# Outputs of a diagonal recurrence as 32-column products in the layout of the Gelu, with the pooling mixer's windows restated

## The chip, the cores and the metric

The kernel runs on one NeuronCore of a Trainium2 chip. The metric is the device time of one execution in microseconds. The kernel is written without a scheduler: each engine has its own list of instructions in program order, and semaphores connect the lists. TensorE (PE) multiplies, with weight loads in a row of their own (PEld); VectorE (DVE), ScalarE (ACT) and GpSimd (POOL) work element by element; SyncE (SP) issues most loads.

## The reference, cut to what matters

One inference step of two layers over 280 tokens (16 meta tokens and 256 prompt tokens, 272 in all, and 8 samples with a state each). The change lies in layer 0, whose mixer has two halves:

```python
u = rmsnorm(h, norm_mix) @ w_in            # 1024 -> 512 pool + 512 ssm
# pooling mixer: windows 2, 4, 8, 16 over time, one for each 128 channels
d = mean(last w rows of u_a) - u_a
y_a = concat(d_g @ w_pool[g]) * pool_scale
# S5 mixer: 32 groups, 16 inputs and 64 complex states each
h_t = lam * h_(t-1) + B u_t
y = Re(C h) + d_skip * u_b
z = gelu(y)
y_b = z * sigmoid(z @ w_glu + b_glu)
h = h + concat(y_a, y_b) @ w_out
```

A dense SwiGLU follows, and layer 1 with gated linear attention and eight experts.

## The kernel before

**Layout.** Features lie on the 128 partitions, tokens in the columns. The recurrence is computed four steps at a time (`STEP = 4`): the 272 prompt tokens are 68 chunks, and with the 8 samples there are `VW` = 76 columns. Two of the 32 groups make one pair `j` of 32 channels, 16 pairs (`ST`) in four groups b of four. `uS` holds the four steps of a chunk stacked on the partitions, 32 channels for each.

**Per group b.** `chunk_input` multiplies `wV` with `uS` and gives the chunk's contribution to the state (8 products for a group, `v_done`). DVE then runs `turn_in`, `scan` and `turn_back` (complex rotation, a real scan, rotation back) and signals `h_ready`. `outputs(b)` forms for each pair a sum of three products with 128 weight columns, which are four steps times 32 channels: `toep` (the influence within a chunk, from `uS`) and twice `cP` (real and imaginary part, from `hP`). So the output has a step's 32 channels on 32 partitions and the pairs next to each other in the columns. z needs it the other way: pair jj of the group on partitions 32 jj, the steps among the tokens. `outputs_gelu` therefore runs 16 activations of 32 x 68 and 4 of 32 x 8 for a group. All products here are fp32, which the trace shows as two passes (each a weight load and a matmul) for a product.

**Tables.** `toep` has two makers: ScalarE's `place_products` writes the parts off its diagonal, DVE's `skip_weights` the diagonal with the skip weights, between groups 0 and 1. Both wait for `k_done` (the products `step_product`), and `outputs(0)` for both.

**Behind the groups.** DVE forms the sample states (`hs_ready`) and then `windows()`: the pooling sums by doubling, and for each of four channel groups the mean less u, `d_ready`. TensorE runs the GLU product (k, the group of z, is the outer loop, four output tiles stay in the banks of pairs 0 and 1), the four pool products, and the output projection, `dense(DENSE_OUT + m, ...)`, eight tiles of eight products, which first waits for `pool_out` 4 and `gated` 4. ScalarE runs the four sigmoids and then the four scaled copies of the pool products; DVE multiplies z by the sigmoids (`gated`). The squares of the next norm, the hi and lo split of x, and the first weights of the FFN start from the projection's tiles.

**Order.** All of it is the hand-written order of the lists. `pairs[2]` has two banks, so `outputs(b)` waits for the Gelus of group b - 2. Elsewhere `bank_free` says which signal frees a bank for a dense product.

Of the kernel before, what the change touches and what calls it, by code (L numbers as in the profile page):

```python
# [9 lines left out]
ALU = mybir.AluOpType  # L10
# [67 lines left out]
DENSE_GLU, DENSE_POOL, DENSE_OUT, DENSE_DOWN, DENSE_IN_O, DENSE_OUT_O = 8, 12, 16, 24, 32, 56  # L78
# [23 lines left out]
def build(nc, xT_d, vecs_d, cst_d, sel_d, s5p_d, h0_d, bcmp_d, ccmp_d, cblk_d, past_d, wpool_d, main_d,  # L102
# [3 lines left out]
    with ctx:  # L106
# [485 lines left out]
        def _(act):  # L592
# [90 lines left out]
            def outputs_gelu(b):  # L683
                act.wait_ge(y_done, b + 1)
                y = pairs[2][:, b % 2, 0:4 * VW].rearrange("p (j m) -> p j m", j=4)
                for jj in range(4):
                    to = z[32 * jj:32 * jj + 32, b, :]
                    steps = to[:, 0:NPROMPT].rearrange("p (m o) -> p o m", o=STEP)
                    for o in range(STEP):
                        nc.scalar.activation(steps[:, o, :], y[32 * o:32 * o + 32, jj, NSAMP:VW], ACT.Gelu_apprx_tanh)  # L690
                    last = nc.scalar.activation(to[:, NPROMPT:T], y[0:32, jj, 0:NSAMP], ACT.Gelu_apprx_tanh)
                last.then_inc(z_ready, 1)
# [15 lines left out]
            copy_input_weights(3)  # L708
            stack_steps(3)
            place_products()  # L710
# [4 lines left out]
            for b in range(4):  # L715
                outputs_gelu(b)
            for m in range(4):
# [5 lines left out]
            for g in range(4):  # L723
                act.wait_ge(dense_done, DENSE_POOL + g + 1)
                nc.scalar.activation(ycat[:, g, :], banks[g % 2][:, 0:T], ACT.Copy,
                                     scale=vecs[:, V_PSCALE + g:V_PSCALE + g + 1]).then_inc(pool_out, 1)
# [259 lines left out]
        def _(dve):  # L986
# [184 lines left out]
            def windows():  # L1171
# [6 lines left out]
                        scr[:, 4 * NPROMPT:4 * NPROMPT + 3 * L].rearrange("p (g t) -> p g t", g=3)]  # L1178
                for g in range(NG):
# [6 lines left out]
                    link(v.tensor_scalar(ycat[:, g, 0:NPROMPT], new[:, 0, 16:], 1.0 / (2 * w), None, ALU.mult))  # L1186
                    link(v.tensor_tensor(ycat[:, g, 0:16], new[:, 0, 16:32], cnt[:, g, :], ALU.mult))
                    link(v.tensor_tensor(ycat[:, g, 0:NPROMPT], ycat[:, g, 0:NPROMPT], upad[:, g, 16:],
                                         ALU.subtract))
# [51 lines left out]
            for b in range(4):  # L1241
# [3 lines left out]
                if b == 0:  # L1245
                    skip_weights()
# [1157 lines left out]
```

## Time and profile before

| | us |
|---|---|
| Median of three runs | 859.04 |
| Lowest and highest run | 858.96, 860.01 |
| Profiled execution | 858.73 |
| Its span, first to last instruction | 856.9 |

| Engine | Busy us | Share of the span |
|---|---|---|
| PE | 825.3 | 96% |
| PEld (weight loads) | 748.4 | 87% |
| DVE | 498.2 | 58% |
| ACT | 444.8 | 52% |
| POOL | 239.4 | 28% |

Times in the trace count from the span's start. The stretch of the recurrence and of what follows it up to the output projection is 60 to 104 us. A matmul's shown duration includes the time in which the next ones already run, so the price of one in a row of many is the distance of starts, not the mean duration. A busy TensorE may run at half its clock; the granted clock stands beside each stretch (1.00 is 2.4 GHz, 0.50 is 1.2 GHz).

### The profile page before, as it was taken

The numbers are of one execution on the slowest core, as the hardware profiler recorded it, in microseconds if no ns is written. First come the engines' busy times: TensorE is split into PE (matmuls) and PEld (weight loads), VectorE is DVE, ScalarE is ACT, GpSimd is POOL, SyncE is SP. The second block draws the span as 40 slices with busy tenths as digits, with TensorE's granted clock in tenths as the row PEclk, the third lists the DMA queues.
The fourth block names the chain that finished last, engine by engine and source line by source line (L and its number), as shares of the span: only waits on it lengthen the run. The fifth ranks groups of instructions, "written<-read, shape, count | busy, mean of one in ns | idle before, by whom it ended". The sixth has DMA issues, their size and how long they took to land.

```text
span 856.9 us, 12639 instructions
## 1 busy us (share of the span) xinstructions
PE 825.3 (96%) x5143; PEld 748.4 (87%) x5143; DVE 498.2 (58%) x786; ACT 444.8 (52%) x652; POOL 239.4 (28%) x104
## 2 busy tenths in 40 slices
PE   7898999999999999999989999999999999999996
PEld 5797789999999999999987878779888988988975
DVE  6989533222222111257563654578799698788985
ACT  4657725343434443465523233356677478577663
POOL 4000025776875974969620000000000000000000
PEclk9997799999999999999999999999999999999999
DMA  9519026435535635545476003288799789879801
GB/s 368 130 50 63 8 98 252 148 127 175 200 140 177 216 99 197 190 157 208 160 244 240 1 27 120 107 319 308 256 348 338 264 296 352 300 255 356 291 1 52
DMA packets 39755, 163.62 MB, mean 191 GB/s; under 512 B 12616, under 2 KB 13912, under 8 KB 32144
## 3 DMA queue, kind: packets, MB, share of 16 engines
q1 hardware_dynamic: 31184, 152.19, 49.8%
q0 software_dynamic: 2528, 9.06, 2.9%
q10 hardware_dynamic: 5984, 1.54, 2.4%
q8 instruction: 42, 0.69, 0.4%
q14 instruction: 17, 0.14, 0.1%
HBM read 156.56 MB, written 6.22 MB: 190 GB/s over the span
## 4 chain that ended last, share of the span: by engine, by line
PE 62%; POOL 14%; issue 12%; DVE 9%; ACT 3%; POOLq 0%; DVEq 0%; ACTq 0%
POOL w_lo L557 14%; PE pair L1696 6%; PE pair L2117 6%; PE pair L2112 5%; PE pair L2113 5%; PE pair L1664 4%; PE pair L1666 4%; PE pair L1665 4%; PE pair L2158 3%; PE pair L2162 3%; PE pair L2159 3%; DVE m_lo L1028 2%; PE pair L2095 2%; PE pair L2178 2%; PE pair L1953 2%
## 5 line engine op out<-in xcount | busy, mean ns | idle before, releaser
L557 POOL TENSOR_TENSOR w_lo<-ring,w_hi 128x2048 fp32r<-128x2048 f32 (+1 forms) x72 | 218.7, 3063 | 113.9 <-ACT w_hi L735 113.9
L1028 DVE TENSOR_TENSOR m_lo<-ring,m_hi 128x1792 fp32r<-128x1792 f32 (+1 forms) x120 | 195.3, 1649 | 37.4 <-ACT m_hi L864 35.9
L864 ACT CAST m_hi<-ring 128x1792 fp32r<-128x1792 f32 (+1 forms) x120 | 166.2, 1396 | 75.1 <-PE pair L2117 56.0
L1664 PE MATMUL pair<-x_hi,w_hi 128*128 128x280 f32 x544 | 159.8, 294 | 1.3 <-POOL w_lo L557 1.2
L1666 PE MATMUL pair<-x_hi,w_lo 128*128 128x280 f32 x544 | 158.2, 291 | 0.0
L1665 PE MATMUL pair<-x_lo,w_hi 128*128 128x280 f32 x544 | 158.2, 291 | 0.0
L735 ACT CAST w_hi<-ring 128x2048 fp32r<-128x2048 f32 x45 | 85.8, 1907 | 63.3 <-PE pair L1666 63.3
L1664 PEld LDWEIGHTS pair<-x_hi,w_hi 128*128 128x128 f32 x544 | 102.3, 188 | 2.7 <-issue 0.9
L1665 PEld LDWEIGHTS pair<-x_lo,w_hi 128*128 128x128 f32 x544 | 102.2, 188 | 0.1
L1666 PEld LDWEIGHTS pair<-x_hi,w_lo 128*128 128x128 f32 x544 | 102.0, 187 | 0.0
L2112 PE MATMUL pair<-m_hi,xg_hi 128*128 128x448 f32 x256 | 95.2, 372 | 0.9 <-ACT xg_lo L899 0.9
L2113 PE MATMUL pair<-m_hi,xg_lo 128*128 128x448 f32 x256 | 93.8, 366 | 0.0
L1696 PE MATMUL pair<-work,ring 128*128 128x280 f32 (+1 forms) x256 | 62.8, 401 | 2.7 <-DVE work L1410 2.1
L2117 PE MATMUL pair<-m_lo,xg_hi 128*128 128x448 f32 x256 | 65.0, 370 | 0.3
L1696 PEld LDWEIGHTS pair<-work,ring 128*128 128x128 f32 x256 | 49.1, 194 | 13.5 <-issue 2.5
L1273 DVE TENSOR_TENSOR work<-pair,rstd 128x280 f32<-128x280 f32 x22 | 9.9, 450 | 76.7 <-PE pair L1666 76.7
L2117 PEld LDWEIGHTS pair<-m_lo,xg_hi 128*128 128x128 f32 x256 | 47.4, 188 | 6.9 <-DVE m_lo L1028 2.9
L1664 PE MATMUL pair<-h_hi,w_hi 128*128 128x280 f32 x176 | 52.5, 298 | 0.6 <-POOL w_lo L557 0.6
L2112 PEld LDWEIGHTS pair<-m_hi,xg_hi 128*128 128x128 f32 x256 | 48.1, 188 | 5.6 <-ACT xg_lo L899 1.1
L2113 PEld LDWEIGHTS pair<-m_hi,xg_lo 128*128 128x128 f32 x256 | 48.1, 188 | 3.8
L1666 PE MATMUL pair<-h_hi,w_lo 128*128 128x280 f32 x176 | 51.3, 291 | 0.0
L1665 PE MATMUL pair<-h_lo,w_hi 128*128 128x280 f32 x176 | 51.2, 291 | 0.0
(367 smaller groups left out, 1378.5 us busy)
## 6 DMA issues: line engine op xcount, KB each, us to landing
ring<-in_main SPq DMA_DIRECT2D x58, 1024.0 KB, 4.9
ring<-in_up SPq DMA_DIRECT2D x64, 896.0 KB, 5.2
ring<-in_down SPq DMA_DIRECT2D x56, 512.0 KB, 5.1
work<-in_sgla POOLq DMA_DIRECT2D x8, 512.0 KB, 5.3
out_glas<-work POOLq DMA_DIRECT2D x8, 512.0 KB, 3.9
xT<-in_xT SPq DMA_DIRECT2D x1, 1120.0 KB, 5.3
out_yT<-xn ACTq DMA_DIRECT2D x4, 132.0 KB, 1.8
out_yT<-xn SPq DMA_DIRECT2D x4, 132.0 KB, 1.8
```

The costliest lines, as they stand in the source:

```text
L557: last = nc.gpsimd.tensor_tensor(w_lo[i % 3][:, t, :], ring[:, i % RAW, :].rearrange("p (t m) -> p t m", m=P)[:, t, :], w_hi[i % 3][:, t, ...
L735: nc.scalar.copy(w_hi[i % 3][:, :, :], ring[:, i % RAW, :].rearrange("p (t m) -> p t m", m=P)).then_inc(w_hi_ready, 1)
L864: nc.scalar.copy(m_hi[n % NHI][:, 0:size], ringf[:, at_:at_ + size]).then_inc(hi_ready, 1)
L1028: v.tensor_tensor(m_lo[:, at_:at_ + size], ringf[:, at_:at_ + size], m_hi[n % NHI][:, 0:size].bitcast(F32), ALU.subtract).then_inc(lo_read ...
L1664: mm(out, wh, hi, start=start, stop=False)
L1665: mm(out, wh, lo, start=False, stop=False)
L1666: return mm(out, wl, hi, start=False, stop=stop)
L1696: last = mm(banks[d % 2][:, c0:T], slot(n)[:, (tile + k) % UT, :], rhs[:, k, c0:], start=(k == 0), stop=(k == kc - 1))
L2112: mm(pairs[x][:, u, 0:HW], xg_hi[:, k, c], w, start=(k == 0), stop=False)
L2113: mm(pairs[x][:, u, 0:HW], xg_lo[:, k, c], w, start=False, stop=False)
L2117: return mm(pairs[x][:, u, 0:HW], xg_hi[:, k, c], m_lo[:, first:first + HW], start=False, stop=(k == DC - 1))
L2158: mm(pairs[2][:, u, :], hG_hi[:, f, :], w, start=(f == 0), stop=False)
```

## The change

**Recurrence outputs.** `outputs(b)` forms each step o and pair jj by itself, with 32 weight columns, into partitions 32 jj and columns o VW: 4 steps x 4 pairs x 3 parts, 48 products with 76 moving columns where 12 were. The 16 `toep` products of a group stand before the wait for `h_ready`, the 32 `cP` products behind it. A group's Gelu is one activation over 128 x 272 and one over 128 x 8. The chunk inputs of groups 2 and 3 have their moving columns twice over (152 for 76); the second copy is overwritten or unused.

**Tables.** `skip_weights` stands before group 0 on DVE, `place_products` before `stack_steps(3)` on ScalarE.

**Windows.** `windows()` stands before the sample states. The sums over the samples' past are taken first, for all four channel groups; each group then has a product for the 16 first tokens, a fused multiply and subtract over the other 256, one over the samples, and a subtraction for the 16.

**What is put together.** The pool products stand between k = 2 and k = 3 of the GLU, and their copies before the sigmoids. The first tile of the projection waits for the gates one by one, ahead of each of its products 4 to 7.

```diff
-DENSE_GLU, DENSE_POOL, DENSE_OUT, DENSE_DOWN, DENSE_IN_O, DENSE_OUT_O = 8, 12, 16, 24, 32, 56
+DENSE_POOL, DENSE_GLU, DENSE_OUT, DENSE_DOWN, DENSE_IN_O, DENSE_OUT_O = 8, 12, 16, 24, 32, 56
...
             def outputs_gelu(b):
                 act.wait_ge(y_done, b + 1)
-                y = pairs[2][:, b % 2, 0:4 * VW].rearrange("p (j m) -> p j m", j=4)
-                for jj in range(4):
-                    to = z[32 * jj:32 * jj + 32, b, :]
-                    steps = to[:, 0:NPROMPT].rearrange("p (m o) -> p o m", o=STEP)
-                    for o in range(STEP):
-                        nc.scalar.activation(steps[:, o, :], y[32 * o:32 * o + 32, jj, NSAMP:VW], ACT.Gelu_apprx_tanh)
-                    last = nc.scalar.activation(to[:, NPROMPT:T], y[0:32, jj, 0:NSAMP], ACT.Gelu_apprx_tanh)
-                last.then_inc(z_ready, 1)
+                y = pairs[2][:, b % 2, 0:STEP * VW].rearrange("p (o m) -> p o m", o=STEP)
+                nc.scalar.activation(z[:, b, 0:NPROMPT].rearrange("p (m o) -> p o m", o=STEP), y[:, :, NSAMP:VW],
+                                     ACT.Gelu_apprx_tanh)
+                nc.scalar.activation(z[:, b, NPROMPT:T], y[:, 0, 0:NSAMP], ACT.Gelu_apprx_tanh).then_inc(z_ready, 1)
...
+            place_products()
             stack_steps(3)
-            place_products()
...
-                    link(v.tensor_scalar(ycat[:, g, 0:NPROMPT], new[:, 0, 16:], 1.0 / (2 * w), None, ALU.mult))
-                    link(v.tensor_tensor(ycat[:, g, 0:16], new[:, 0, 16:32], cnt[:, g, :], ALU.mult))
-                    link(v.tensor_tensor(ycat[:, g, 0:NPROMPT], ycat[:, g, 0:NPROMPT], upad[:, g, 16:],
-                                         ALU.subtract))
-                    link(v.tensor_reduce(t4[:, 0:NSAMP], pbuf[:, g, :, 16 - 2 * w:], AX.X, ALU.add))
-                    v.scalar_tensor_tensor(ycat[:, g, NPROMPT:T], t4[:, 0:NSAMP], 1.0 / (2 * w), pbuf[:, g, :, PAST],
-                                           ALU.mult, ALU.subtract).then_inc(d_ready, 1)
+                    v.tensor_tensor(heads[:, g], new[:, 0, 16:32], cnt[:, g, :], ALU.mult)
+                    v.scalar_tensor_tensor(ycat[:, g, 16:NPROMPT], new[:, 0, 32:], 1.0 / (2 * w), upad[:, g, 32:],
+                                           ALU.mult, ALU.subtract)
+                    link(v.scalar_tensor_tensor(ycat[:, g, NPROMPT:T], means[:, g], 1.0 / (2 * w), pbuf[:, g, :, PAST],
+                                                ALU.mult, ALU.subtract))
+                    v.tensor_tensor(ycat[:, g, 0:16], heads[:, g], upad[:, g, 16:32], ALU.subtract).then_inc(d_ready, 1)
...
+            skip_weights()
             for b in range(4):
                 turn_in(b)
                 scan(b)
                 turn_back(b)
-                if b == 0:
-                    skip_weights()
-
+
+            windows()
             dve.wait_ge(h_ready, 4)
...
-                last = mm(pairs[b % 2][:, x, jj * VW:(jj + 1) * VW], wV[:, j, x, :], uS[:, j, NSAMP:],
-                          start=True, stop=True)
+                r = 2 if b >= 2 else 1
+                last = mm(pairs[b % 2][:, x, jj * VW:(jj + r) * VW].rearrange("p (r m) -> p r m", r=r), wV[:, j, x, :],
+                          bc(uS[:, j, NSAMP:].unsqueeze(1), [P, r, VW]), start=True, stop=True)
...
-                pe.wait_ge(h_ready, b + 1)
-                for jj in range(4):
+                def step_outputs(jj, o, part):
                     j = 4 * b + jj
-                    out = pairs[2][:, b % 2, jj * VW:(jj + 1) * VW]
-                    mm(out, toep[:, j, :], uS[:, j, 0:VW], start=True, stop=False)
-                    for x in range(2):
-                        last = mm(out, cP[:, j, x].rearrange("p d c -> p (d c)"), hP[:, x, j, 0:VW],
-                                  start=False, stop=(x == 1))
+                    out = pairs[2][32 * jj:32 * jj + 32, b % 2, o * VW:(o + 1) * VW]
+                    if part == 0:
+                        return mm(out, toep[:, j, 32 * o:32 * o + 32], uS[:, j, 0:VW], start=(o == 0), stop=False)
+                    return mm(out, cP[:, j, part - 1, o, :], hP[:, part - 1, j, 0:VW], start=False,
+                              stop=(part == 2 and o == STEP - 1))
+
+                for part in range(3):
+                    if part == 1:
+                        pe.wait_ge(h_ready, b + 1)
+                    for o in range(STEP):
+                        for jj in range(4):
+                            last = step_outputs(jj, o, part)
                 last.then_inc(y_done, 1)
...
+            def gate_part(k):
+                if 3 <= k < DC - 1:
+                    pe.wait_ge(gated, k - 2)
+
             for m in range(DC):
                 if m == 0:
                     pe.wait_ge(pool_out, 4)
-                    pe.wait_ge(gated, 4)
-                dense(DENSE_OUT + m, W_OUT_E, DC * m, DC, ycat)
+                dense(DENSE_OUT + m, W_OUT_E, DC * m, DC, ycat, between=None if m else gate_part)
```

TensorE before, from the last chunk inputs of group 2 on: `pair<-work` at line 1771 is the `toep` product, line 1773 the two `cP` products, line 1751 the chunk inputs. The four pairs of a group stand one behind the other.

```order
L1751 MATMUL pair<-work,ring 128x76 x9
L1771 MATMUL pair<-work 128x76
L1773 MATMUL pair<-work,ring 128x76 x2
L1771 MATMUL pair<-work 128x76
L1773 MATMUL pair<-work,ring 128x76 x2
L1771 MATMUL pair<-work 128x76
L1773 MATMUL pair<-work,ring 128x76 x2
L1771 MATMUL pair<-work 128x76
L1773 MATMUL pair<-work,ring 128x76 x2
L1751 MATMUL pair<-work,ring 128x76 x8
```

TensorE after, from the same place to the output projection (line 1772 is the `toep` product, 1773 the `cP` products, 1829 the GLU, 1822 the pool products, 1696 the projection):

```order
L1752 MATMUL pair<-work,ring 128x152 x8
L1772 MATMUL pair<-work 32x76 x16
L1773 MATMUL pair<-work,ring 32x76 x32
L1752 MATMUL pair<-work,ring 128x152 x8
L1772 MATMUL pair<-work 32x76 x16
L1773 MATMUL pair<-work,ring 32x76 x32
L1772 MATMUL pair<-work 32x76 x16
L1773 MATMUL pair<-work,ring 32x76 x32
L1772 MATMUL pair<-work 32x76 x16
L1773 MATMUL pair<-work,ring 32x76 x32
L1829 MATMUL pair<-work,ring 128x280 x12
L1822 MATMUL pair<-work 128x280 x4
```

A group is now 16 products ahead of `h_ready` and 32 behind it, and four of the GLU's 16 products stand behind the pool products.

DVE after, at the start of group 0 (line 1137 and 1138 end the table `cP`, 1198 to 1207 are the skip weights, 1218 to 1223 `turn_in`):

```order
L1137 TENSOR_TENSOR ring<-sq 64x4x16x16
L1138 TENSOR_TENSOR ring<-work 64x4x16x16
L1198 TENSOR_TENSOR sq<-cst,work 32x512
L1205 TENSOR_TENSOR work<-pair,sq 32x16x32
L1207 COPY work<-work 32x16x32 x3
L1218 COPY work<-pair 128x2x32
L1219 TENSOR_TENSOR sq<-pair,work 128x544
```

The skip weights stood behind line 1239 of group 0, the end of its `turn_back`.

## Rows read from the trace of the kernel before

**Rows 1.** The page, second part: granted TensorE clock in 40 slices of the span

```profile
PEclk9997799999999999999999999999999999999999
```

**Rows 2.** Stretches: from:to and length, busy time and count by engine, then granted clock

```profile
74.60:86.00 11.40, 10.22 (x48) 9.83 (x47) 11.09 (x22) 7.63 (x31) 0.00 (x0) 0.50 0.95 10
86.00:91.20 5.20, 5.15 (x24) 5.18 (x25) 4.92 (x16) 4.86 (x19) 1.24 (x2) 0.50 0.09 28
91.20:95.10 3.90, 3.90 (x11) 2.86 (x11) 3.59 (x11) 3.49 (x14) 0.00 (x0) 0.50 0.00 0
95.10:100.70 5.60, 5.60 (x25) 4.54 (x24) 2.54 (x10) 4.02 (x11) 0.00 (x0) 1.00 0.00 0
```

**Rows 3.** Timeline of DVE: start, us, instruction, shape, count, idle time before and its releaser

```profile
56.60 1.22 DVE L1142 TENSOR_TENSOR ring<-work 64x1024 f32<-64x1024 f32 x1
59.67 0.23 DVE L1218 COPY work<-pair 128x64 f32<-128x64 f32 x1 [1.85 <-PE pair L1751]
...
65.61 0.67 DVE L1198 TENSOR_TENSOR sq<-cst,work 32x512 f32<-32x512 f32 x1
...
68.34 0.23 DVE L1218 COPY work<-pair 128x64 f32<-128x64 f32 x1
...
85.47 0.44 DVE L1239 TENSOR_TENSOR work<-sq 128x272 f32<-128x272 f32 x1
...
88.03 1.35 DVE L1184 TENSOR_TENSOR xn<-work 128x1148 f32<-128x1148 f32 x1
...
97.09 0.17 DVE L1191 SCALAR_TENSOR_TENSOR work<-work 128x8 f32<-128x8 f32 x1
```

**Rows 4.** Timeline of PE, the same columns; a count is of passes

```profile
64.76 2.13 PE L1751 MATMUL pair<-work,ring 128*128 128x76 f32 x18
68.37 0.45 PE L1771 MATMUL pair<-work 128*128 128x76 f32 x2 [1.48 <-DVE work L1207]
...
74.31 0.45 PE L1771 MATMUL pair<-work 128*128 128x76 f32 x2 [1.25 <-DVE work L1239]
...
86.05 0.68 PE L1771 MATMUL pair<-work 128*128 128x76 f32 x2 [0.45 <-DVE work L1239]
...
91.22 9.68 PE L1813 MATMUL pair<-work,ring 128*128 128x280 f32 x32
100.74 1.11 PE L1821 MATMUL pair<-work 128*128 128x280 f32 x4
102.09 1.18 PE L1821 MATMUL pair<-work 128*128 128x280 f32 x4 [0.25 <-ACT work L725]
103.86 7.81 PE L1696 MATMUL pair<-work,ring 128*128 128x280 f32 x32 [0.58 <-ACT work L725]
...
111.98 3.94 PE L1696 MATMUL pair<-work,ring 128*128 128x280 f32 x16
115.75 0.64 PE L1824 MATMUL pair<-work,cst 128*128 128x280 f32 x2
```

**Rows 5.** Timeline of ACT, the same columns

```profile
64.05 3.52 ACT L679 COPY work<-pair 32x512 f32<-32x512 f32 x6
...
91.46 1.18 ACT L690 ACTIVATE work<-pair 32x68 f32<-32x68 f32 x4 [0.40 <-PE pair L1773]
...
96.74 0.17 ACT L691 ACTIVATE work<-pair 32x8 f32<-32x8 f32 x1
96.92 1.28 ACT L721 ACT_TABLE_LOAD   x1
```

**Rows 6.** Timeline of PE at the attention scores, cut behind 3, 4 and 32 passes

```profile
452.46 0.40 PE L1953 MATMUL pair<-work 128*34 128x68 f32 x3
...
452.46 0.48 PE L1953 MATMUL pair<-work 128*34 128x68 f32 x4
...
452.29 3.69 PE L1953 MATMUL pair<-work 128*17 128x34 f32 x32
```

**Rows 7.** The page, fifth part: weight loads of the fp32 dense products

```profile
L1696 PEld LDWEIGHTS pair<-work,ring 128*128 128x128 f32 x256 | 49.1, 194 | 13.5 <-issue 2.5
```

More of the change, by code:

```diff
@@ L716, in _ @@
                 outputs_gelu(b)
+            for g in range(4):
+                act.wait_ge(dense_done, DENSE_POOL + g + 1)
+                nc.scalar.activation(ycat[:, g, :], banks[g % 2][:, 0:T], ACT.Copy,
+                                     scale=vecs[:, V_PSCALE + g:V_PSCALE + g + 1]).then_inc(pool_out, 1)
             for m in range(4):
@@ L722, in _ @@
                                      bias=vecs[:, V_BGLU + m:V_BGLU + m + 1]).then_inc(sig_ready, 1)
[L723 to L726, printed above, removed]
             act.wait_ge(pool_states, 2 * 16)
@@ L1178, in windows @@
                         scr[:, 4 * NPROMPT:4 * NPROMPT + 3 * L].rearrange("p (g t) -> p g t", g=3)]
+                means = scr[:, 512:512 + NG * NSAMP].rearrange("p (g b) -> p g b", g=NG)
+                heads = scr[:, 576:576 + NG * 16].rearrange("p (g t) -> p g t", g=NG)
+                for g in range(NG):
+                    last = v.tensor_reduce(means[:, g], pbuf[:, g, :, 16 - (2 << g):], AX.X, ALU.add)
+                link(last)
                 for g in range(NG):
@@ L1260, in _ @@
             v.tensor_tensor(hS[:, 1], q[2], buS[:, 1], ALU.add).then_inc(hs_ready, 1)
-            dve.wait_ge(hs_ready, 1)
-            windows()
             dve.wait_ge(pool_states, 2 * 16)
@@ L1671, in bank_free @@
                     return
-                if d < DENSE_GLU:
+                if d < DENSE_POOL:
                     pe.wait_ge(u_copied, d - 1)
@@ L1675, in bank_free @@
                     pe.wait_ge(u_copied, 8)
+                elif d < DENSE_GLU:
+                    pe.wait_ge(pool_out, d - DENSE_POOL - 1)
                 elif d < DENSE_OUT + 2:
-                    pe.wait_ge(pool_out, d - DENSE_POOL - 1)
+                    pe.wait_ge(pool_out, d - DENSE_OUT + 3)
                 elif d < DENSE_DOWN + 2:
@@ L1809, in _, with pool_products @@
             pe.wait_ge(v_used, 4)
+            def pool_products():
+                pe.wait_ge(late_loaded, 4 * 16)
+                for g in range(4):
+                    pe.wait_ge(d_ready, g + 1)
+                    bank_free(DENSE_POOL + g)
+                    mm(banks[g % 2][:, 0:T], wpool[:, g, :], ycat[:, g, :], start=True, stop=True).then_inc(dense_done, 1)
             for k in range(4):
+                if k == 3:
+                    pool_products()
                 pe.wait_ge(z_ready, k + 1)
@@ L1816, in _ @@
                         last.then_inc(dense_done, 1)
-            pe.wait_ge(late_loaded, 4 * 16)
-            for g in range(4):
-                pe.wait_ge(d_ready, g + 1)
-                bank_free(DENSE_POOL + g)
-                mm(banks[g % 2][:, 0:T], wpool[:, g, :], ycat[:, g, :], start=True, stop=True).then_inc(dense_done, 1)
             def add_square(i, k):
```

## The prediction

> **What bounds the kernel now.** I read the granted clock along the page first, then the stretch that the change touches (60 to 104 us) engine by engine: four stretches with their clock, the DVE timeline, the PE timeline, the ACT timeline. The clock stands at 1.00 nearly everywhere and dips to 7 tenths early on (the fourth and fifth slice of 40, 64 to 107 us) [rows 1], and the stretches place the dip: from 74.6 to about 95 us TensorE has 0.50, that is 1.2 GHz, although it is busy for 10.2 of 11.4 us [rows 2]. Before it fell, TensorE had stood idle for 1.48 and 1.25 us within six microseconds [rows 4].
>
> On DVE the chain of four groups runs without a gap from 59.67 to 85.91 (85.47 + 0.44), the last `h_ready`. In its middle stand the skip weights, 65.61 to 68.34, 2.7 us [rows 3]. Behind it `windows` takes 88.03 to 97.26. From `h_ready` 4 on, TensorE is the bound and never waits for ScalarE until the pool products: `outputs(3)` 86.05 to 91.22 (24 passes of an fp32 product in 5.2 us, 0.215 us each, at half clock), the 32 passes of the GLU 91.22 to 100.74 (9.5 us, of which the first 3.9 at 0.50), the pool products and the wait for their copies to 103.86, where the output projection begins [rows 2, 4]. The Gelus of group 3 end at 96.91, but the GLU's passes for k = 0 to 2 were not done then: 100.74 less the 8 passes of k = 3 at 0.236 us is 98.85. So **ScalarE's time for Gelu, four times 5.4 us, is already hidden** behind a slow TensorE [rows 4, 5]. What follows 103.86 (projection, squares, split of the first FFN weights) starts from signals of the projection, so a shift of its start should move the end by the same amount. I take the start of the projection, T = 103.86, as the mark.
>
> **DVE.** The skip weights go ahead of the loop. DVE idles from 57.82 to 59.67 for the first chunk input [rows 3]; `k_done` is older. So 2.70 us of them fill 1.85 us of idle time and delay the first turn by 0.85 to 0.9 us, and the 2.73 us in the middle vanish: `h_ready` 4 comes at 85.91 - 1.85 = 84.05. The new `windows` stands ahead of the sample states, with one large operation fewer for each group of channels and the same four small sums, taken first; I price it at no more than its old 9.2 us [rows 3]. It then ends by 93.3 at the latest, and TensorE comes to the last pool product at about 94 at the earliest (below), so it costs nothing; each microsecond beyond would count. The sample states, 2.1 us behind it, end by 95.5, before the first gate is due.
>
> **ScalarE.** `place_products` moves ahead of `stack_steps(3)`: 3.5 us [rows 5] into a stretch in which ScalarE waits, and `toep_ready` comes before the 64.05 at which these copies begin now. This frees TensorE at 68.37, where it idled until the last copy of the skip weights at 68.31. Gelu goes from 20 activations a group to 2. The old one takes 0.29 us for 68 columns of 32 rows and 1.18 for four [rows 5]; the new one has the same 272 columns over 128 rows, so I bound it by 0.45 and 1.2 us. On the path lies nothing of either. The table load (1.28 us) for the sigmoid now follows the pool copies, during k = 3 of the GLU. The first sigmoid's start to the last gate takes some 2.6 us (four activations and multiplications in turn), so with a pool copy and the load the last gate falls about 4.5 us behind the last pool product; TensorE asks for it after 8 + 14 passes of 0.236 us, 5.2 us. Hidden, with 0.7 us to spare.
>
> **TensorE, the disputed part.** Each group had 12 products (24 passes) with 128 weight columns and 76 moving ones; it has 48 (96 passes) with 32 weight columns. 32 of these passes (the `toep` ones) can run ahead of `h_ready`, 64 cannot. No row of the trace shows four products in four column strips, so I bound a pass. A pass with 280 moving columns takes 3.77 us / 16 = 0.236 us [rows 4], 0.84 ns a column, so 76 columns stream in **64 ns**. The score products bear this out for narrow weights: the third and the fourth of their passes, with 51 weight and 102 moving columns, end 0.08 us apart [rows 6], where 102 columns would make 0.086. The weight load no longer decides at 32 columns. The top bound is a pass of the widths of today, 18 in 2.13 us [rows 4], 112 ns. The low bound is a quarter of 64, 16 ns, if four strips run side by side entirely. I take **32 ns**: the four products of a step go to four strips, but the two passes of one product share a strip, so that at best the last pass of one lies beside the first of the next. That is half of 64 (and, between ends far apart, nearer to it than to 112). At half clock it is 64 ns.
>
> On the first point the Trainium skill speaks against the change: its page TensorE: Matmul & The Clock Gate (Part 3: Packing small matmuls) has weight loads overlap running matmuls only if the row groups differ, and here all products use all rows. The projection shows the contrary, since passes follow each 0.236 us although the mean load lasts 194 ns [rows 4, 7]; by the rule a small pass would be some 27 + 64 ns and T near 114. The same part states that matmuls in different column groups run concurrently, 2.38 times for three of them; by that figure a pass would be 27 ns and T 0.3 us earlier at full clock. No row here shows that overlap.
>
> **The sum.** After `h_ready` 4 come 64 passes, the GLU's 32, and the pool products. These take 2.3 us (100.74 to the end of the second pair, 102.09 + 0.95) and no longer the wait of 0.58 us for the last copy, as k = 3 of the GLU lies behind them [rows 4]. What clock? With passes of 32 ns TensorE would finish group 1 at about 75, then wait some 2 us for `h_ready` 3 (78.1) and 2.7 us for `h_ready` 4. Today the clock fell after idle stretches of 1.48 and 1.25 us [rows 4]. So I expect it to fall again, and to rise a few microseconds into the GLU as now:
> T = 84.05 + 64 x 0.064 (4.1) + 0.1 + 9.5 + 2.3 = **100.05**, 3.8 us earlier. The wider products of groups 2 and 3 (152 columns for 76) cost 0.25 us each where nobody waits.
> The profiled execution took 858.73 us around a span of 856.9, 0.3 below the median of 859.04. So 858.73 - 3.8 = 854.9, and as a median 855.2.
>
> **Rivals.**
> 1. The overlap holds and the clock stays at 2.4 GHz. For it: TensorE has work from 67 to 75 without a gap, with the wider moving side. Against it: the two idle stretches. T = 84.05 + 2.1 + 0.1 + 32 x 0.236 (7.55) + 2.3 = 96.1, that is 7.8 us: 851.2.
> 2. No overlap, full clock: TensorE becomes the bound from 67 us on, as it works 384 passes. T = 67.0 + 2.05 + 384p + 7.55 + 2.3 = 78.9 + 384p, at 64 ns 103.5: 858.7, no difference.
> 3. Slower: the same queue of passes, dearer than 64 ns. The 32 score passes took 3.69 us, 0.11 us each with 17 to 68 weight columns [rows 6], and half clock doubles 64 ns to 127. At 112 ns T = 121.9, 18 us later: 877. The point where it decides is 65 ns a pass (78.9 + 384 x 0.065 = 103.86); DVE stays the bound below about 46.
> 4. The change does little of what it says: the pieces of `windows` or the pool copies become late, or DVE's 1.85 us are lost. 3.8 - 1.85 leaves 2.0: 857.1.
>
> **How the numbers follow.** Main case 0.42 (855.2), rival 1 0.25 (851.2), rival 2 0.13 (858.7), rival 3 0.15 (861 to 880), rival 4 0.05. About 0.2% (1.7 us) can be told from no change. Faster: 0.42 + 0.25 + 0.03 = 0.70; same 0.14; slower 0.16. The range runs from 850.5 (rival 1 with a pass of 20 ns) to 859.5 (rival 2 with half a microsecond of drains), leaving rival 3 out.
>
> **What would show it.** In the profile after: the products of line 1773 start on the mean every 32 ns (full) or 64 ns (half clock), 64 of them after the last `h_ready`; this comes near 84.0; DVE has no gap before it; skip weights end near 60.5; the output projection starts at 100, and all later stretches are as long as now. A spacing over 65 ns, or an `h_ready` that waits for TensorE's chunk inputs, would make the forecast wrong on the slow side; a granted clock of 1.00 from 74 to 90 us on the fast side.

## Result, and the profile after

The kernel after took 854.47 us as the median of eight runs (850.37 to 857.74), beside 858.97 for the kernel before in as many (857.29 to 860.90). The ratio is 0.9946, with a 95% interval of 0.9923 to 0.9969: faster by about 4.6 us, where 3.8 were forecast. The profiled execution took 854.1 us around a span of 852.3. The output projection begins at T = 99.02 (before 103.86 [rows 4]; forecast 100.05), and from there to the end of the span it is 753.3 us, before 753.0 (856.9 - 103.86). So in this pair of profiles all of the gain lies ahead of the mark.

The PE timeline of the kernel after, from the first narrow products on (start, us, instruction, shape, count of passes, idle time before and what ended it):

```profile
68.08 0.73 PE L1772 MATMUL pair<-work 128*32 128x76 f32 x32
68.64 1.25 PE L1773 MATMUL pair<-work,ring 128*32 128x76 f32 x64
69.82 2.33 PE L1752 MATMUL pair<-work,ring 128*128 128x152 f32 x16
72.08 0.73 PE L1772 MATMUL pair<-work 128*32 128x76 f32 x32
72.63 0.56 PE L1773 MATMUL pair<-work,ring 128*32 128x76 f32 x21
77.04 1.61 PE L1773 MATMUL pair<-work,ring 128*32 128x76 f32 x42 [3.84 <-issue]
...
81.77 1.00 PE L1773 MATMUL pair<-work,ring 128*32 128x76 f32 x11 [0.42 <-issue]
84.61 0.59 PE L1773 MATMUL pair<-work,ring 128*32 128x76 f32 x10 [1.84 <-issue]
...
86.02 2.35 PE L1773 MATMUL pair<-work,ring 128*32 128x76 f32 x61
88.30 6.66 PE L1829 MATMUL pair<-work,ring 128*128 128x280 f32 x24
94.80 1.11 PE L1822 MATMUL pair<-work 128*128 128x280 f32 x4
96.11 1.18 PE L1822 MATMUL pair<-work 128*128 128x280 f32 x4 [0.20 <-ACT work L715]
97.13 2.05 PE L1829 MATMUL pair<-work,ring 128*128 128x280 f32 x8
99.02 7.24 PE L1696 MATMUL pair<-work,ring 128*128 128x280 f32 x30
```

Two things are to be seen. The first group's 96 passes start within 1.74 us (68.08 to 69.82), 18 ns each: four strips of columns run side by side almost entirely, and a narrow pass costs little more than half of what I took. And from group 1 on TensorE stands still in front of passes that wait for no data: "issue" is idle time for which the profile shows no releaser. The longest of these gaps is 3.84 us, and what it delays is passed on: `outputs(2)`, whose `h_ready` came at 78.07, is done only at about 85.0. `outputs(3)` therefore begins its first 32 passes at 84.88, behind `h_ready` 4, and reaches the GLU at 88.30.

DVE in the same execution, the skip weights and the last turn back, then `windows`:

```profile
59.16 1.28 DVE L1207 COPY work<-work 32x512 f32<-32x512 f32 x3
...
83.45 0.44 DVE L1239 TENSOR_TENSOR work<-sq 128x272 f32<-128x272 f32 x1
83.81 0.57 DVE L1178 TENSOR_REDUCE sq<-work 128x8 f32<-128x16 f32 x4
...
91.00 0.18 DVE L1249 COPY work<-work 128x32 f32<-128x32 f32 x1
```

The skip weights end at 60.44 (59.16 + 1.28), `h_ready` 4 comes at 83.89 (85.91 before [rows 3]), and `windows` runs 83.81 to 91.07.

The clock, as stretches of the kernel after (from:to, length, busy time and count by engine, granted clock, DMA share, GB/s):

```profile
74.00:78.00 4.00, 0.96 (x32) 0.96 (x36) 3.90 (x9) 0.00 (x0) 0.00 (x0) 0.77 1.94 18
78.00:82.00 4.00, 3.15 (x98) 2.52 (x87) 3.90 (x9) 0.69 (x2) 0.00 (x0) 0.80 1.13 14
82.00:86.00 4.00, 2.05 (x54) 1.69 (x57) 3.90 (x11) 0.63 (x2) 0.00 (x0) 0.62 0.18 2
86.00:90.00 4.00, 4.00 (x75) 3.42 (x68) 3.83 (x14) 0.72 (x4) 0.00 (x0) 0.52 0.02 4
90.00:94.00 4.00, 4.00 (x19) 3.22 (x18) 2.89 (x14) 0.00 (x0) 0.66 (x1) 1.00 0.00 0
```

It fell, as before, and is at 1.2 GHz for nearly all of `outputs(3)` and the start of the GLU. It fell in two shorter pieces (76.2 to 79.6, 83.0 to 89.8) and rose again sooner than before [rows 2].

The mark, 4.84 us earlier, splits by the starts of the timelines: `h_ready` 4 gives 2.02 (85.91 to 83.89); from there to the GLU 0.90 (5.31 to 4.41); the GLU's 32 passes 1.1 (9.52 to 8.4); the pool products and their copies 0.8 (3.12 to 2.33, 94.80 to 97.13).

ScalarE, the Gelus of the last group and the activations behind them:

```profile
88.41 0.66 ACT L686 ACTIVATE work<-pair 128x272 f32<-128x272 f32 x1 [2.36 <-PE pair L1773]
...
97.84 1.28 ACT L721 ACT_TABLE_LOAD   x1
...
100.28 0.88 ACT L721 ACTIVATE work<-pair,vecs 128x280 f32<-128x280 f32 x2 [0.26 <-DVE work L1264]
```

A group's Gelu is now 0.7 us instead of 5.4. The last sigmoid ends at 101.16, the output projection runs from 99.02 without a wait: load and gates are hidden, as forecast.

### The profile page after: what moved, and what is told of

The parts are those of the page before. It is cut to its first block, busy times and chain, and to the rows that moved or that the text cites. A ratio compares the mean times of both kernels' runs of the same rounds, so it can differ in the third digit from the quotient of the medians.

```text
span 852.3 us, 13139 instructions
## 1 busy us (share of the span) xinstructions
PE 817.8 (96%) x5431; PEld 740.3 (87%) x5431; DVE 496.0 (58%) x786; ACT 426.4 (50%) x580; POOL 239.3 (28%) x104
## 4 chain that ended last, share of the span: by engine, by line
PE 58%; POOL 15%; issue 11%; DVE 10%; ACT 4%; DMA 2%; POOLq 0%; SPq 0%; DVEq 0%; ACTq 0%
POOL w_lo L557 15%; PE pair L1696 6%; PE pair L2131 6%; PE pair L2126 5%; PE pair L2127 5%; PE pair L1662 4%; PE pair L1663 4%; PE pair L1664 4%; PE pair L2172 3%; PE pair L2176 3%; PE pair L2173 3%; DVE m_lo L1024 2%; PE pair L2109 2%; PE pair L2192 2%; PE pair L1967 2%
```

## What holds TensorE up: late instructions, or a rate?

The gaps of "issue" were in no step of the prediction. Two theories: A, the instructions of TensorE come late, because their loads share the DMA engines with something; B, narrow products use up instructions faster than they can arrive, whatever else the DMAs carry, so gaps come wherever 96 passes stand in a row. For A speaks what the DMA queues did from 60 to 90 us. Kernel after (queue, kind: packets, MB, share of 16 engines; then an issue, KB, us to landing):

```profile
q10 hardware_dynamic: 4640, 0.28, 67.6%
q8 instruction: 3, 0.05, 0.8%
...
out_pools<-work ACTq DMA_DIRECT2D x1, 240.0 KB, 20.0
```

The pool states go out of `upad` and `pbuf` in 4640 packets, nearly all of 60 bytes, 0.28 MB that keep the engines busy for two thirds of 30 us, while blocks of instructions have to pass.

**Staged.** ScalarE first copies the states into two dense tiles (`pstage`, `sstage`), and the DMAs read these.

```diff
+            nc.scalar.copy(pstage, upad[:, :, 16 + NPROMPT - PAST:])
+            link(nc.scalar.copy(sstage, pbuf[:, :, :, 1:]))
-            act.dma_start(poolp_d, upad[:, :, 16 + NPROMPT - PAST:])...
-            act.dma_start(pools_d, pbuf[:, :, :, 1:])...
+            act.dma_start(poolp_d, pstage).then_inc(pool_states, 16)
+            act.dma_start(pools_d, sstage).then_inc(pool_states, 16)
```

> The changed kernel, with the pooling states first copied by ScalarE into a contiguous tile, so that they leave in 256 packets of 240 and 1920 bytes instead of 4608 of 60. Theory A (late instructions): the gaps in TensorE's rows of products at 73 to 77 and 80 to 85 us, which the profile calls issue, come from instruction loads that wait behind these small packets. Then the gaps (7 us in all) shrink below 0.5 us, the outputs of group 3 end at 85 to 86 instead of 88.3, the output projection starts at 95.6 to 97.3 instead of 99.0, and the time is 1.7 to 3.4 us below that of the changed kernel, 851 to 853. Theory B (rate): the narrow products use up instructions faster than they can arrive, whatever else the DMAs carry. Then the gaps stay above 4 us, the projection starts at 99 and the time is as after the change, 854.5.

The same two views of this kernel, the queues and then the PE timeline:

```profile
q10 hardware_dynamic: 288, 0.28, 2.7%
q8 instruction: 4, 0.07, 0.9%
```

```profile
72.72 1.27 PE L1777 MATMUL pair<-work,ring 128*32 128x76 f32 x64 [0.60 <-DVE work L1243]
...
78.54 2.17 PE L1777 MATMUL pair<-work,ring 128*32 128x76 f32 x64 [4.02 <-DVE work L1243]
...
84.36 1.28 PE L1777 MATMUL pair<-work,ring 128*32 128x76 f32 x64 [2.63 <-DVE work L1243]
85.57 7.57 PE L1833 MATMUL pair<-work,ring 128*128 128x280 f32 x24
```

The same bytes in 288 packets, the same passes as short as before, and every gap is now a wait for `h_ready` on DVE. The last 64 passes begin right behind `h_ready` 4 (84.31) and end in 1.2 us. T = 97.19. B falls, since the rate of issue is that of the kernel after. T lies where theory A had put it, but the time does not: it is 856.17 us in six runs, where 851 to 853 were expected. On this chip the kernel before took 860.27, so the ratio is 0.9938 (0.9914 to 0.9962), which can't be told from that of after.

**Few states.** The DMAs of the pool states are cut to a small part, with nothing else added. The kernel then leaves most of these states out of its output; it serves only to place the cause.

```diff
-            act.dma_start(poolp_d, upad[:, :, 16 + NPROMPT - PAST:])...
-            act.dma_start(pools_d, pbuf[:, :, :, 1:])...
+            act.dma_start(poolp_d[:, 0:1, :], upad[:, 0:1, 16 + NPROMPT - PAST:])...
+            act.dma_start(pools_d[:, 0:1, 0:1, :], pbuf[:, 0:1, 0:1, 1:])...
```

> The changed kernel that leaves out most of the pooling states: it writes only channel group 0 of the prompt's and channel group 0 of the first sample's, 256 packets of 60 bytes. Theory A: as in the staged one, no gap over 0.5 us, projection from 95.6 to 97.3. Theory B: gaps above 4 us in all, projection at 99.

T = 97.16 with `h_ready` 4 at 84.27, the same as staged to a few hundredths, again without a gap of "issue"; 856.17 us in one run. So it is the packets, and not what the copies of the staged kernel shift.

**After, again.** The kernel after, unchanged, beside others on one chip.

> The changed kernel once more, unaltered, so that it can be compared with the others on this chip. In the first profile after the change 15.1 us passed from the last h_ready (83.9) to the start of the output projection (99.0), and 753.3 from there to the end. If the later stretches are what makes runs of one kernel differ, the first number stays within 1 us and the second is about 753 or about 757, as it was in three of the four runs that followed. Theory A (late instructions behind the small packets) expects gaps called issue again in the rows of products at 73 to 85 us, at other places by some chance.

Its PE timeline:

```profile
73.12 0.59 PE L1773 MATMUL pair<-work,ring 128*32 128x76 f32 x21 [0.61 <-DVE work L1239]
75.32 1.04 PE L1773 MATMUL pair<-work,ring 128*32 128x76 f32 x42 [1.61 <-issue]
...
85.64 0.59 PE L1773 MATMUL pair<-work,ring 128*32 128x76 f32 x10 [4.21 <-issue]
```

The gaps come back in the same places: behind the 21st of these passes of group 1, and ahead of the last 10 of group 2, as in the first profile. Their lengths do not (1.61 and 4.21 us here, 3.84 and 1.84 there). That they would come at other places was expected, and is not so. A fixed place in the list of instructions and a length by chance is what a block of instructions on its way would make. Of the six profiles with narrow products and the small packets all have the gap behind the 21st pass, and all but the same strip have the other too; the four profiles with narrow products and without the packets have neither.

What is late in it is less clear. The view of the DMA queues over the first gap of the first profile of after, 72.1 to 79.7 us, has no packet of an instruction queue at all:

```profile
q10 hardware_dynamic: 1960, 0.12, 181.1%
```

In the staged kernel the same stretch of time has one of each instruction queue. So the gap is not the time of a block on its way as these queues show it: TensorE stands still while only the small packets move, and the next block starts 2.7 us after it has gone on (77.04). That the packets cause the gap is shown; that an instruction load is what they delay is argued from "issue" and the fixed place.

T = 99.43, 14.7 us behind `h_ready` 4; time 856.11, ratio 0.9958 (0.9941 to 0.9975).

**Before, staged.** The same staging in the kernel before.

> The kernel before the change with the pooling states staged as 256 larger packets. It issues 96 passes a stretch of 24 us where the changed one issues 384, and shows no gap called issue in its rows of products; so by theory A nothing changes: 17.9 us from the last h_ready to the projection. If the small packets also slow the engines' reads or the clock, it is over 1 us shorter.

T = 103.94 and 858.72 us in one run, beside a median of 859.4 for before: nothing. The kernel before has the same 4640 packets, but its group has 24 passes where the new one has 96, and its timeline shows no "issue" there [rows 4]. In these runs the cost of the packets comes only with the short passes.

## What the narrow products are worth

**Same strip.** The four steps of a strip follow each other, so neighbouring products share a strip. Nothing else differs.

```diff
-                    for o in range(STEP):
-                        for jj in range(4):
+                    for jj in range(4):
+                        for o in range(STEP):
```

> The changed kernel with the pairs in the outer loop and the steps in the inner one: the same 48 products of a group, but four in a row go to the same 32-column strip. If the 16 ns of a pass come from passes side by side in different strips, a pass now takes about 64 ns at 2.4 GHz, TensorE becomes the bound from 67 us on, the projection starts at 103 or later and the time is 858 to 866. If narrow weights alone make a pass cheap, it stays at 16 ns and the time at 854.5.

Its PE timeline, group 0, the longest gap, and the end of group 3:

```profile
69.07 2.55 PE L1773 MATMUL pair<-work,ring 128*32 128x76 f32 x61
71.55 2.33 PE L1752 MATMUL pair<-work,ring 128*128 128x152 f32 x16
...
81.37 2.91 PE L1773 MATMUL pair<-work,ring 128*32 128x76 f32 x40 [5.28 <-issue]
...
89.77 2.55 PE L1773 MATMUL pair<-work,ring 128*32 128x76 f32 x61
92.25 5.93 PE L1829 MATMUL pair<-work,ring 128*128 128x280 f32 x24
```

61 passes from 69.07 to 71.55 are 41 ns each, against 18: alternating the strips is worth a factor of 2.2. The Trainium skill's page TensorE: Matmul & The Clock Gate (Part 3: Packing small matmuls) has 2.38 times for three column groups, with 512 moving columns; four with 76 gave 2.2 here. T = 102.23 and 859.16 us, 0.9992 (0.9974 to 1.0009): the whole gain is gone. But 41 ns is also well below the 64 that I priced a serial pass at.

Not all of this loss is the price of a pass. The profile also has the longest gap of all, 5.28 us, and the clock at half behind it:

```profile
82.00:86.00 4.00, 4.00 (x66) 4.00 (x65) 3.90 (x10) 0.67 (x2) 0.00 (x0) 0.50 0.31 6
```

From the end of the gap at 81.37 on TensorE works without a break up to the pool products, and never waits for `h_ready` again. An estimate from 41 and 18 ns: the 64 passes behind `h_ready` 4 take 1.5 us more (2.6 for 1.2), and the 96 of a group 3.9 us, still less than the 5.8 from one `h_ready` to the next on DVE. So without gap and half clock the overlap alone would be worth some 1.5 us at the mark. Same strip with dense states, which would show it, was not run.

**Wide outputs.** The changed kernel with the old products and the old 20 activations a group; the `toep` products stand behind the wait for `h_ready` again. Everything else of the change stays.

```diff
-                    out = pairs[2][32 * jj:32 * jj + 32, b % 2, o * VW:(o + 1) * VW]
+                    out = pairs[2][:, b % 2, jj * VW:(jj + 1) * VW]
...
+                    mm(out, toep[:, j, :], uS[:, j, 0:VW], start=True, stop=False)
```

> The changed kernel with the outputs and the Gelus as before the change (12 products with 128 weight columns and 20 activations a group); the rest of the change stays. By the sum of the prediction the skip weights give 1.85 us and the wait for the last pool copy 0.6 to 0.8, so the projection starts near 101.3 and the time is 856.4 or so, half of the whole gain; the narrow outputs bring the other 2 us. If all of the gain is theirs, the time is 859.0; if none is, 854.5.

```profile
84.75 0.68 PE L1776 MATMUL pair<-work 128*128 128x76 f32 x2 [0.76 <-DVE work L1243]
...
89.92 7.36 PE L1827 MATMUL pair<-work,ring 128*128 128x280 f32 x24
```

The packets are there, the gaps of "issue" are not. T = 101.34 (`h_ready` 4 at 84.61, so 16.7 behind it), as expected; the time, 858.98, 0.9983 (0.9962 to 1.0004), is above the 856.4 expected. The narrow products with their gaps take 15.1 and 14.7 behind `h_ready` 4, without gaps 12.9: the new outputs are worth 1.6 to 2.0 us at the mark as the change has them, and 3.8 with dense states. That is the worth of width and order together. 8 of the 24 old passes behind `h_ready` 4 are `toep` passes, and at 0.215 us each (24 in the 5.17 us from 84.75 to 89.92) they make 1.7 us that moving them ahead of the wait might have saved without any narrow product. This was not run.

## The other parts of the change

**Narrow inputs.** The chunk inputs of groups 2 and 3 stay at 76 moving columns.

```diff
-r = 2 if b >= 2 else 1
+r = 1
```

> The changed kernel with 76 moving columns in the chunk inputs of groups 2 and 3 instead of 152. If the wider ones keep the clock up, it falls one stretch earlier, at 72 to 75 us instead of 76; since DVE is the bound there, the projection would start at most 1 us later and the time stays within 0.2% of the changed kernel. If they are of no use, TensorE is 0.5 us shorter in total where nobody waits: no change either. A projection that starts more than 2 us later would say that the clock of group 1 decides more than I think.

T = 97.83, 13.8 behind `h_ready` 4, and 854.76 us, 0.9946 (0.9925 to 0.9967). The clock fell somewhat sooner (73.8 us, 76.2 in after), but no loss can be seen in one profile and ten runs. The wider products were not needed.

**Skip weights in the middle.** They stand behind the first group again.

```diff
-            skip_weights()
             for b in range(4):
                 ...
                 turn_back(b)
+                if b == 0:
+                    skip_weights()
```

> The changed kernel with the skip weights back between groups 0 and 1 on DVE. The prediction's step: h_ready 4 comes 1.85 us later (2.73 us in the middle against 0.88 at the start), 85.8 instead of 83.9, and the projection as much later, 856.3. TensorE's toep products of group 0 wait until 68.3 again. If TensorE rather than DVE sets the end of the groups (because of its gaps), h_ready moves but the projection by less than 1 us, 855.

```profile
79.47 1.60 PE L1774 MATMUL pair<-work,ring 128*32 128x76 f32 x42 [4.60 <-issue]
...
86.52 2.17 PE L1774 MATMUL pair<-work,ring 128*32 128x76 f32 x61
...
98.60 5.59 PE L1697 MATMUL pair<-work,ring 128*128 128x280 f32 x23
```

`h_ready` 4 came at 85.87, 2.0 us later than in after, and yet T = 98.60 is no later. The gaps had kept TensorE at group 2 until about 85.4 anyway (its last 10 passes start at 85.11 here, at 84.61 in after), and 32 passes of group 3 that need no `h_ready` come next, so what DVE gained found nobody ready. Time 855.51, 0.9957 (0.9940 to 0.9973). The 1.85 us of DVE, a term of the forecast, are real on DVE and swallowed in this kernel. What they are worth with dense states, where TensorE does wait for `h_ready` 4, was not run.

**Old tail.** The end of the mixer in its old order: all of the GLU and its sigmoids, then the pool products and their copies, then the projection, which waits for all four gates.

```diff
-DENSE_POOL, DENSE_GLU, DENSE_OUT, ... = 8, 12, ...
+DENSE_GLU, DENSE_POOL, DENSE_OUT, ... = 8, 12, ...
...
-                if k == 3:
-                    pool_products()
...
+            pool_products()
```

> The changed kernel with the old end: the pool products behind all of the GLU, their copies behind the sigmoids, and the projection waits for all four gates. By the prediction the wait for the last copy, 0.58 us, comes back between the last pool product and the projection, and with the sigmoids ahead of the copies up to 0.2 more; the stretch from the GLU's end through the pool products is 3.1 us and not 2.3. Rival: the gates become late, since the GLU no longer leaves ScalarE time for them behind the copies: then the wait is over 1.5 us.

```profile
87.86 0.59 PE L1771 MATMUL pair<-work,ring 128*32 128x76 f32 x10 [3.68 <-issue]
...
99.77 1.11 PE L1820 MATMUL pair<-work 128*128 128x280 f32 x4
...
102.89 3.33 PE L1694 MATMUL pair<-work,ring 128*128 128x280 f32 x13 [0.58 <-ACT work L721]
```

The wait of 0.58 us ahead of the projection is back to the hundredth [rows 4], and the pool products with their copies take 3.12 us against 2.33. This part of the change is worth 0.8 us at the mark. T = 102.89 owes the rest to a gap of 3.68 us that came late enough (in front of 87.86) to hold `outputs(3)`. The time, 860.98 (1.0006, 0.9986 to 1.0026), is 5 us over the kernel after again, more than those 0.8. The gaps add up to 8.7 us in this profile, against 5.8 in after, again (`waits`, 66 to 92 us); whether longer gaps make up the rest in most runs, one profile can't tell.

## Is the rest of it the clock?

With the gaps gone, the 64 passes behind `h_ready` 4 run at full clock, but the start of the GLU does not. Of the staged kernel:

```profile
85.60:88.80 3.20, 3.20 (x11) 2.42 (x8) 3.06 (x11) 0.67 (x2) 0.00 (x0) 0.50 0.02 5
```

Ahead of it TensorE had waited 4.0 and 2.6 us for DVE. **Staged and warm** fills these two waits with four products of 512 columns each, whose results nobody reads:

```diff
                     if part == 1:
+                        if b >= 2:
+                            pe.wait_ge(u_copied, 8)
+                            for _ in range(4):
+                                mm(banks[0], ident, work[:, 3264:3264 + 512], start=True, stop=True)
                         pe.wait_ge(h_ready, b + 1)
```

> The staged kernel (pooling states leave in 256 larger packets) with four products of no use, 512 moving columns each, before the wait for h_ready in groups 2 and 3, where TensorE waits 4.0 and 2.6 us. Theory W (idle TensorE loses the clock): it stays at 2.4 GHz through groups 2 and 3, the 64 last passes take 1.1 us instead of 1.2 to 2.2, the first three quarters of the GLU 5.7 us instead of 7.4, and the projection starts 11.1 us behind h_ready instead of 12.9 (staged). Time 1.8 us below the staged kernel and 3 to 4 us below the changed one. Rival: small products lower the clock, not the idleness: then the useless ones run at half clock, 1.7 us each, delay group 3 by 3 us or more, and nothing is gained.

PE timeline, then a stretch, as above:

```profile
84.13 1.27 PE L1777 MATMUL pair<-work,ring 128*32 128x76 f32 x64 [0.38 <-DVE work L1243]
85.34 5.93 PE L1837 MATMUL pair<-work,ring 128*128 128x280 f32 x24
...
95.32 7.71 PE L1700 MATMUL pair<-work,ring 128*128 128x280 f32 x32
```

```profile
82.00:86.00 4.00, 3.62 (x72) 2.11 (x71) 3.90 (x10) 0.54 (x2) 0.00 (x0) 1.00 0.02 4
```

The clock stays at 1.00 from 60 to 100 us, so it was the waits that had lowered it and not the short passes, which are the same here. `h_ready` 4 is not delayed (84.08), the GLU's first 24 passes take 5.76 us, 0.24 each, and T = 95.32, 11.24 us behind `h_ready` 4. Yet the time is 855.37 us, 0.9949 (0.9922 to 0.9976), no better than after and not the 3 to 4 us less that were expected: from T to the end it was 758.6 us in this profile, 5.3 more than in after. One place of it is seen in the stretch 453.4 to 460.2, first of this kernel, then of after:

```profile
453.40:460.20 6.80, 6.80 (x38) 4.60 (x37) 1.07 (x6) 1.07 (x3) 0.00 (x0) 0.51 0.61 254
```

```profile
453.40:460.20 6.80, 6.80 (x56) 5.32 (x55) 1.64 (x8) 2.75 (x6) 0.00 (x0) 1.00 0.83 349
```

TensorE is busy throughout in both, at half clock in the one; the same 32 score passes take 5.70 us in place of 3.69. Nothing was changed there.

**Warm again** is the same kernel a second time, to tell chance from a payback.

> The staged kernel with the useless products, once more. Its first profile had 11.2 us from the last h_ready to the output projection and 758.6 from there to the end, with the granted clock at 0.50 in stretches near 358, 426 and 453 us that the profile before the change does not have. If the first number belongs to the kernel and the second to the run, the first is within 0.2 us again and the second lies anywhere from 753 to 759; the time then is 851 to 857. If the second is a price of the kernel itself, it is 758 to 759 again.

T - `h_ready` 4 is 11.24 again (84.30, 95.54), so the local gain is solid. T to the end was 756.9. The kernel before has half clock in two places behind T (at 497.9 and 535.4 us), and both profiles of the warm kernel have these, 3 to 5 us earlier; the first has three more, this one has one more (at 424.9 us); time 854.37, 0.9943 (0.9922 to 0.9963). Over all profiles (the ratio is to runs of the kernel before on the same chip, whose median was 858.97 for the first two rows, 860.27 for same strip, wide outputs, staged and few states, 859.49 for after, again, skip weights in the middle, narrow inputs and staged, warm, and 859.40 for the rest; half clock is the time in us behind T with a granted clock of 0.50, without the last 3.9 to 4.7 us of the span, in which every profile has it and TensorE has no work left):

| Kernel | `h_ready` 4 | T | T - `h_ready` 4 | T to end | Half clock | Median | Ratio to before |
|---|---|---|---|---|---|---|---|
| before | 85.91 | 103.86 | 17.95 | 753.0 | 6.8 | 858.97 | |
| after | 83.89 | 99.02 | 15.1 | 753.3 | 6.8 | 854.47 | 0.9946 |
| after, again | 84.71 | 99.43 | 14.7 | 756.1 | 13.7 | 856.11 | 0.9958 |
| same strip | 84.58 | 102.23 | 17.6 | 753.1 | 6.8 | 859.16 | 0.9992 |
| wide outputs | 84.61 | 101.34 | 16.7 | 757.3 | 17.1 | 858.98 | 0.9983 |
| old tail | 84.58 | 102.89 | 18.3 | 755.5 | 13.7 | 860.98 | 1.0006 |
| skip weights in the middle | 85.87 | 98.60 | 12.7 | 755.6 | 13.7 | 855.51 | 0.9957 |
| narrow inputs | 84.03 | 97.83 | 13.8 | 755.3 | 13.7 | 854.76 | 0.9946 |
| staged | 84.31 | 97.19 | 12.9 | 757.2 | 13.7 | 856.17 | 0.9938 |
| few states | 84.27 | 97.16 | 12.9 | 757.1 | 13.7 | 856.17 | one run |
| staged, warm | 84.08 | 95.32 | 11.2 | 758.6 | 20.5 | 855.37 | 0.9949 |
| staged, warm, again | 84.30 | 95.54 | 11.2 | 756.9 | 13.7 | 854.37 | 0.9943 |
| before, staged | 85.92 | 103.94 | 18.0 | 753.0 | 6.8 | 858.72 | one run |

The stretch behind the mark varies by 5.6 us between profiles, more than the 4.1 by which T differs between after, again (99.43) and staged, warm (95.32). The clock accounts for it: the four profiles with 753.0 to 753.3 us behind T have 6.8 us of half clock there, the seven with 13.7 us have 755.3 to 757.2, and 17.1 and 20.5 go with 757.3 and 758.6. The kernel after is on both sides of this, once with 6.8 and once with 13.7.

So the intervals of after, staged, warm, narrow inputs and skip weights in the middle overlap, and which of them is fastest can't be said; the marks order them, the times only part them from before. Nor is it shown that what is won at the mark arrives at the end: on one chip staged, warm has its T 4.1 us ahead of after, again, and a median only 0.7 us lower. All four profiles of changed kernels without the small packets have 756.9 us or more behind T, and of the seven changed kernels with them two have 753.3 or less. Whether that is chance, these runs don't tell.

## Why the prediction was right, and where not

**DVE: right.** `h_ready` 4 at 83.89, forecast 84.05; skip weights ended at 60.44, forecast near 60.5; `windows` took 7.3 us, "no more than its old 9.2"; nothing waited for it. But the skip weights in the middle show that this term was not additive: with TensorE behind, the earlier `h_ready` alone moved T by nothing. The sum starts at `h_ready` 4, and the way to T in the kernel after does not: it starts at the last 10 passes of group 2, 84.61 (85.64 in the second profile), which came later than `h_ready` 4.

**The narrow pass: mis-sized, and the cancelling of two errors.** I took 32 ns at full clock and 64 at half. Starts show 18 ns at full clock and 37 at half (61 passes, 86.02 to 88.30): the low bound of 16 was close, and the argument that the two passes of one product keep half of the overlap from working was wrong. By that term alone, 64 passes behind `h_ready` 4 should have taken 1.2 to 2.4 us, where the sum has 4.1; staged, they took 1.2. The kernel after took 4.41 to the GLU, against my 4.2, because the instructions of group 2 came late and 32 more passes fell behind `h_ready` 4. The late instructions were in no term. The sum came out near by luck: the pass was priced too high by about as much as they cost.

**The serial pass of rival 2 and 3: mis-sized too.** 64 ns from 0.84 ns a column of a 280-column pass was not a rate that carries over; 41 ns was measured in one strip, below the 46 from which TensorE would be the bound, so rival 2 could not have come true by this mechanism. At half clock the same strip took 64 ns (32 passes from 82.14 to 84.20), close to the 65 at which the gain is gone, so rival 3 is not ruled out for a TensorE that has lost both overlap and clock. Nor did the weight load set the price: the rule that weight loads overlap running matmuls only if the row groups differ, which the prediction weighed from the Trainium skill's page TensorE: Matmul & The Clock Gate (Part 3: Packing small matmuls), would by the prediction's estimate make some 91 ns of a pass that took 18.

**The clock: right that it falls, too pessimistic on when it rises.** The GLU's 32 passes took 8.4 us (6.50 and 1.89), forecast 9.5, because the clock rose 1.5 us into the GLU and not 3.9. That is the larger part of T's error of 1.03 us (100.05 to 99.02). Rival 1 with a clock that stays up is what the warm kernel became: T = 95.3 and 95.5, priced at 96.1.

**Pool products and gates: right.** 2.33 us against 2.3; the copies' 0.58 us back in the old tail; the gates never late.

**Later stretches as long as now: right in the pair compared, not in general.** 753.0 and 753.3 us, but up to 758.6 in other profiles. The difference is half clock in places behind T, which the prediction took as unchanged. That a shift of T moves the end by the same amount is shown for that pair alone.

**Left open.** That many small packets make TensorE stand still is shown by taking them away; that it is an instruction load which they hold up, and where on the way (a shared DMA engine, its queue, memory), is not. Why the clock falls behind T in some profiles and not in others is not known either. And 41 ns for passes in one strip has no account here; in a part of groups 2 and 3 they even follow each 37 ns (58 from 86.25 to 88.38).

## What to carry to other kernels

Products with a quarter of the weight columns cost less than a quarter here, if neighbours in the list go to different column strips: 96 passes took 1.74 us (68.08 to 69.82) where the 24 wide ones of the kernel before took 2.74 (from 68.37 [rows 4] to 71.11, where the next chunk inputs start). In one strip 96 take 3.9, and the split is a loss; the order of the loops decides over that. Whoever multiplies the number of instructions should look in the DMA view at what else is under way, as a small-packet transfer that cost nothing before may then hold TensorE up. And where many variants differ by a microsecond or two, a mark inside the trace tells them apart when the total no longer can. It does not tell what reaches the end: for that the granted clock behind the mark has to be compared too.

## What was new about the hardware

- A pass of 76 moving and 32 weight columns in fp32 costs 18 ns with four strips in turn and 41 ns in one strip (after, and same strip), both at 2.4 GHz; at 1.2 GHz it is 37 and 64.
- 4640 packets, nearly all of 60 bytes, 0.28 MB in all, took up to 20.0 us to land, and TensorE stood for up to 5.3 us at a time with no releaser shown; 288 packets with the same bytes landed in 5.6 us, without a gap. The Trainium skill's page Runtime: NRT & Kernel Launch (Instruction fetch mechanics) calls the cost of crossing to the next block of instructions "mostly hidden"; if the gaps are such crossings, as their fixed place suggests, it is not hidden here while such packets are under way.
- A Gelu over 128x272 takes 0.67 us out of the product's bank with a strided write, where 16 of 32x68 and four small ones took 5.4.
- Useless wide products in waits of 2.6 and 4.0 us kept the granted clock at 1.00, and the way from `h_ready` 4 to T took 1.7 us less (12.9 to 11.2, twice).
- The same kernel took 753.3 us from T to the end in one profile and 756.1 in another, with 6.8 and 13.7 us of half clock there.
